# Moving the weighing of the gated outputs behind the scaling and the masks in a state-space round

**Profiler page.** The page is one execution under the profiler, slowest core; times in us unless marked ns, Lnnn a source line. Parts: engine busy times, 40 slices in busy tenths (PEclk is TensorE's granted clock), DMA queues, the critical chain, the costliest instruction groups (busy, mean ns, idle before and its releaser), DMA issues.

```text
span 2468.4 us, 35912 instructions
## 1 busy us (share of the span) xinstructions
PE 2355.1 (95%) x13675; PEld 2033.7 (82%) x13675; DVE 951.0 (39%) x1393; ACT 796.2 (32%) x958; POOL 745.4 (30%) x420
## 2 busy tenths in 40 slices
PE   7999999998999999999999999988999999999996
PEld 6888888886877777888888888877888888888885
DVE  4221221223778887532545544543232211221223
ACT  4211221223433533432555555543223211221222
POOL 2322232223133433333333333322332232233231
PEclk9999999999999999999999999999999999999998
DMA  3222212222111111123111111102232222222211
GB/s 106 59 66 62 59 55 64 59 63 99 52 30 32 34 34 34 45 83 86 43 44 44 43 44 43 43 26 69 75 121 68 60 60 61 66 59 60 68 53 66
DMA packets 251486, 144.47 MB, mean 59 GB/s; under 512 B 4944, under 2 KB 247808, under 8 KB 251408
## 3 DMA queue, kind: packets, MB, share of 16 engines
q1 hardware_dynamic: 248304, 130.63, 18.7%
q0 software_dynamic: 2336, 12.58, 1.4%
q10 hardware_dynamic: 768, 0.13, 0.0%
HBM read 133.89 MB, written 9.44 MB: 58 GB/s over the span
## 4 chain that ended last, share of the span: by engine, by line
PE 71%; issue 15%; DVE 8%; POOL 4%; ACT 2%; DMA 1%; ACTq 0%; DVEq 0%; POOLq 0%; SPq 0%
PE slot L397 62%; POOL wlo L1659 3%; DVE ca L1311 2%; PE aux L565 1%; PE aux L551 1%; PE aux L680 1%; PE slot L449 1%; PE aux L534 1%; POOL q L1772 1%; DVE e L1392 1%; PE aux L561 1%; PE aux L648 1%; PE aux L673 1%; PE aux L661 1%; DVE rh L1372 0%
## 5 line engine op out<-in xcount | busy, mean ns | idle before, releaser
L1659 POOL TENSOR_TENSOR wlo<-raw,whi 128x1024 fp32r<-128x1024 f32 x212 | 526.2, 2482 | 1328.3 <-ACT whi L753 1328.2
L397 PE MATMUL slot<-xh,whi 128*128 128x272 f32 (+1 forms) x2672 | 705.3, 346 | 26.5 <-POOL wlo L1659 13.9
L397 PE MATMUL slot<-xh,wlo 128*128 128x272 f32 (+1 forms) x2672 | 694.5, 341 | 0.0
L397 PE MATMUL slot<-xl,whi 128*128 128x272 f32 (+1 forms) x2672 | 689.7, 340 | 0.0
L397 PEld LDWEIGHTS slot<-xh,whi 128*128 128x128 f32 x2672 | 501.3, 189 | 97.5 <-issue 21.5
L397 PEld LDWEIGHTS slot<-xh,wlo 128*128 128x128 f32 x2672 | 505.9, 189 | 59.8
L397 PEld LDWEIGHTS slot<-xl,whi 128*128 128x128 f32 x2672 | 503.6, 189 | 58.7
L753 ACT ACTIVATE whi<-raw 128x1024 fp32r<-128x1024 f32 x241 | 253.0, 1050 | 303.9 <-PE slot L397 292.4
L397 PE MATMUL slot<-ah,whi 128*128 128x272 f32 (+1 forms) x704 | 183.4, 342 | 0.0
L397 PE MATMUL slot<-al,whi 128*128 128x272 f32 (+1 forms) x704 | 181.8, 340 | 0.0
L397 PE MATMUL slot<-ah,wlo 128*128 128x272 f32 (+1 forms) x704 | 181.6, 339 | 0.0
(11 more groups left out here) (265 smaller groups left out, 2540.7 us busy)
## 6 DMA issues: line engine op xcount, KB each, us to landing
raw<-in_ffn_w_gate_up SPq DMA_DIRECT2D x88, 512.0 KB, 3.8
raw<-in_w_in SPq DMA_DIRECT2D x81, 512.0 KB, 3.9
raw<-in_ffn_w_down SPq DMA_DIRECT2D x32, 448.0 KB, 3.7
raw<-in_ffn_w_down SPq DMA_DIRECT2D x16, 512.0 KB, 3.9
raw<-in_ssd_w_proj SPq DMA_DIRECT2D x8, 512.0 KB, 3.7
raw<-in_hg_w_proj SPq DMA_DIRECT2D x8, 512.0 KB, 3.8
raw<-in_w_out SPq DMA_DIRECT2D x8, 512.0 KB, 3.8
h_spill<-h POOLq DMA_DIRECT2D x1, 3072.0 KB, 10.0
```

Of the source, the lines that this page charges most:

```text
L397: mm = pe.matmul(slot[b][:, PC + u:PC + v], w[b][:, t, :], x[:, t, u + off:v + off], start=(t == 0 and p == 0 and q == 0), stop=(t == k - ...
L1659: pool.tensor_tensor(wlo[s % 2][:, :, :], raw[s % 2][:, :, :], whi[s % 2][:, :, :].bitcast(F32), ALU.subtract).then_inc(w_lo, 1)
```

**Old kernel.**

| what | value |
|---|---|
| median of 3 runs | 2471.88 us (2467.62 to 2472.94) |
| the profiled execution | 2470.09 us, span 2468.4 us |
| TensorE busy | 2355.1 us (95%) |
| VectorE busy | 951.0 us (39%) |
| ScalarE busy | 796.2 us (32%) |
| GpSimd busy | 745.4 us (30%) |
| chain that ended last | TensorE 71%, issue 15%, VectorE 8%, GpSimd 4% |

**Reference program.**

```python
y_diag = einsum(CB, Lm, xdt)                 # within a chunk of 128 tokens
states = einsum(Bc, decay_to_end, xdt)       # one update of the state per chunk
dec * h + st                                 # scan over the chunks: the carried states
y_off  = einsum(Cc, prev, exp(acs))          # carried products, scaled
y = (y_fwd + y_bwd) + d_skip * xs
y = y * silu(z)                              # the gate
return rmsnorm(y, norm_w)                    # square sum over channels, norm weights
```

**Change tried.** In the loop, the call of `weighted` for the group G moves from between the state updates and the decay operands of group N to behind the scaling of N's carried products and the masks of its key-query products (both in `ssd_carried`). Its operations stay the same, and so do its call for the last group and all other engines' lists.

```diff
--- before.py
+++ after.py
@@ -1437,10 +1437,10 @@
                 gates(S_STEPS[4][1], G)
                 low(J_SSD + 6 + 5, 6, g)
                 ssd_updates(N)
-                weighted(G)
                 decays(0, N)
                 low(J_SSD + 6 + 6, 6, g)
                 ssd_carried(N)
+                weighted(G)
                 own.leave(GROUPS - 1)
             for k in range(5):
                 if k:
```

**Predicted.** TensorE was taken to bound the kernel, with VectorE setting its pace in the state-space rounds. A job about 3.4 us late in each of three passes made 10 us, about 0.4% slower: 2482 us, range 2475 to 2487.

**After the run.** The kernel now needs 0.77% more time.

The changed kernel took 2487.32 us (median of 4 runs, 2486.07 to 2488.42), the kernel before, run beside it, 2469.75 us (4 runs, 2466.38 to 2472.94). The ratio is 1.0077, with an interval from 1.0065 to 1.009: 17.6 us slower. The forecast was slower, 2482 us, about 10 us more than before; the time lies just outside its range of 2475 to 2487 us.

A forecast was written before the change was run, and what follows sets the result against it.

The forecast's parts named there:

- the new idle time: VectorE before scaling the carried products: scaling starts 1.8 us earlier, not 5.6, so 3.6 us of idle time are new.
- how late the split, and with it the job, comes: Weight split behind the moved weighing: 3.8 us later; TensorE's next projection job therefore starts about 3.4 us late each pass.
- that both engines shift together: After the late split: VectorE's convolution is as late as TensorE's job, about 3.4 us, and nothing gives it back.
- The rival end: Carried products: TensorE's wait there counts, slack hides the late split; three times 1.8 us gained, about 2466.5 us; faster: chance 0.04.

**Why the prediction was right in direction and too small.**

**The main cause.** The move takes 5.6 us of weighing out of a stretch in which VectorE would otherwise wait for TensorE's first carried products, and puts it ahead of the weight split that TensorE's next projection job needs. VectorE then stands idle for 3.74 us a pass and comes to that split 6.2 us late, and TensorE waits for it 7.24, 7.24 and 6.57 us in the three passes, where it hadn't waited for it at all. With half of the weighing put back into the idle stretch, 9.8 of the 17.9 us lost in the rounds came back. With the split put ahead of the weighing, and the weighing still behind the masks, 10.2 us came back (2477.24 us, ratio 1.0034), but 7.1 of them in the last pass, where no convolution stands behind the weighing. In the first two passes only 1.4 and 1.8 us came back, because TensorE then waited 6.2 us for the decay operands that VectorE makes behind the late convolution. So in these two passes the price is VectorE's lateness, whichever of its results TensorE needs first, and only in the last one the late split itself.

**Right: the new idle time.** The prediction had the scaling of the carried products start 1.8 us earlier, not 5.6, with 3.6 us of idle time before it, because TensorE's first products aren't there sooner. Measured: 1.75 us earlier, 3.74 us idle.

**Wrong in size: how late the split, and with it the job, comes.** The term that the forecast added up three times was a job that starts 3.4 us late, from a split 3.8 us late, with the weighing at the 5.6 us that it took before. The split starts 6.2 us later and the job 5.7 us in the first pass, because the weighing takes 7.8 us in its new place. Before the change it ran while GpSimd was idle; now TensorE's step 0 has just released GpSimd's decay operands, and the weighing's square and sum take up to 1.79 us instead of 0.96. With GpSimd held back until the split was made, the weighing fell to its old length (5.7 us), TensorE's waits to 5.2, 5.2 and 4.4 us, and the rounds were 5.5 us shorter (2480.81 us). With GpSimd held back only until the last sum, nothing was gained (2488.85 us): the copies and the split behind it were stretched instead, 2.00 us for copies that take 0.32 alone. The Trainium skill, page "SBUF — State Buffer", section "SBUF: two separate sides", says that a VectorE operation with two SBUF inputs and a GpSimd operation that reads SBUF share one pair of ports, which one of them holds for its whole instruction. The 1.79 us of the two-input square beside GpSimd and the 0.95 us without agree.

**Left out: the clock.** The prediction counted the wait and let the job behind it run at its old pace, without giving a reason. But the granted clock fell to 0.50 (1.2 GHz) during the wait and came back only after up to 6 us of the job: 11.40, 10.30 and 9.95 us for jobs that take 8.68, 8.68 and 8.53 us at full clock. With TensorE kept busy by products that nothing reads, the job began as late as in the changed kernel, but at full clock, and the rounds were 5.9 us shorter than in the same kernel without these products (283.2 against 289.1 us). The Trainium skill, page "TensorE: Matmul & The Clock Gate", section "HAM oscillation — how this bites in real kernels", tells of a loop in which each wait for a DMA makes the next piece of work start on the low clock; with waits for VectorE this trace agrees, in each of the three passes.

**Left out: a clock loss that goes away.** Before the change, the 2.2 us that TensorE waited for the scaling were followed by a low clock in two of three passes, and the carried products behind them took 4.97 and 4.98 us. Now they take 3.54: 2.9 us are given back.

**The sum, mended.** Forecast were three times 3.4 us, 10.2 us, and nothing else. Read from the traces, the job starts 5.7, 4.2 and 3.6 us late, 13.5 us in all, with the 2.9 us given back already in it, and then takes 2.7, 1.6 and 1.4 us longer at the low clock, 5.8 us. These make 19.2 us, against 17.9 measured in the rounds and 17.6 in the time. Of the 1.3 us between, 0.9 are shorter waits of TensorE for decay operands (11.9 us, before 12.8); the rest isn't assigned. GpSimd's and the clock's share were each measured with the other still there, never with both taken away.

**Not quite right: that both engines shift together.** VectorE got part of its lateness back, since its convolution now ran without GpSimd beside it (4.33 us, not 5.87), while TensorE lost more to the clock. In the steps after, VectorE waited for TensorE: its wait for the step's products before the gating grew from 1.63 to 5.40 us in the first pass. So in the changed kernel the late job set the pace, and VectorE's lateness was hidden behind it; but with the split put ahead it still cost 6.4 of the 7.8 us in the first pass and 3.2 of the 5.0 in the second.

**The other side.** The rival end, that the 1.8 us won at the carried products were all that counts, didn't come: they were won (1.75 us) and lost in the next wait.

**What to carry to other kernels.**

Before moving an operation on an engine that isn't the bottleneck, ask what it filled: work that stands in a wait costs nothing there, and can cost its full length where the bottleneck needs what stands behind it. Moving only the next result ahead of it helps only as far as the results after that aren't needed as soon. Its length has to be read for the new place, with what GpSimd does beside it there, not taken over from the old one. And a new wait on TensorE is priced with the slower clock of the work behind it: here some 20 us of waits in three passes brought another 6 us of slow products.

**What the runs showed of the hardware.**

- Copies of 12 elements a partition and less on VectorE, three of them 0.32 us before, took 2.00 us beside GpSimd's tensor operations, one of them 1.01 us where one alone takes 0.17. This suggests that beside GpSimd the number of VectorE's operations counts, not only their size; no run varied the number.
- Holding GpSimd back moves its share to whatever VectorE does next. Ahead of the split its work stretched the weighing by 2.2 us a pass; behind the split the convolution took 6.53 us instead of 4.33, and the rounds were still 5.5 us shorter.
- The same program in the same stage can meet the low clock or miss it: in the kernel before, waits of 2.2 us were followed by a drop in two of three passes, and in the recurrent stage two kernels with the same code there differed by 5.2 us.
